# Hybrid encoder layer on eight cores: another order of the first loads, first matrices cast on the chip, later squares tied to tiles ahead, and own matrices in 14 pieces

## What was changed

- The conditioning vector comes as one row; TensorE spreads it over the partitions by a product with ones. `w_mod1` is packed so that each of its 8 pieces has a shift block and its scale block, and `modc` is finished four blocks at a time. All of this still stands ahead of the first `hT` in VectorE's program.
- `Wv` and `Wk` are loaded as f32 by SP's queue; ScalarE casts `Wv`, VectorE casts `Wk` in four parts. SP's list of first loads is interleaved.
- The edge rows become a tile of 32 rows, tile 4; the two halo tiles become tiles 33 and 34, and their transposes stand in steps 6 and 7. Their mask is applied to the halo's products.
- Norm work has events of its own (`n1`: square, sum, factor; `n2`: scale on ScalarE or VectorE), so that tiles 5 to 11 are squared in step 0 (12 to 15 in step 1); before, step 0 also did tiles 8 to 15. GpSimd scales all but the 11 tiles named in `ON_ACT` and `ON_DVE`.
- In steps 1 to 3 the transposes of the next step stand behind `v`, in pairs in places. The later `w_mod2` blocks start one step later.
- The own matrices come in 14 pieces, two a step in steps 3 to 9.

```diff
+EDGE, HALO = 4, (33, 34)
+ON_ACT, ON_DVE = (1, 3, 4, 5, 7, 33, 34, 41), (6, 8, 10)
...
+def normed(S, i):
+
+    special = {1: [[12], [13], [14], [15]], 2: [[16, 17], [18], [19], [20]], 3: [[21], [22], [23], [24, 25]],
+               5: [[30], [31], [32, 33], [34]], 6: [[35], [36], [37], [38]], 7: [[39, 40], [41], [42], [43]]}
+    if S in special:
+        return special[S][i]
+    return [g for g in [10 + 4 * S + i if S < 5 else 12 + 4 * S + i] if g < NG]
+
+
...
+def with_norms(order):
+    L = []
+    for key in order:
+        L.append(key)
+        if key[0] == "v" and key[1]:
+            L += [("n1", g) for g in normed(*key[1:])]
+        if key[0] == "k" and key[1]:
+            L += [("n2", g) for g in normed(*key[1:]) if g in ON_ACT + ON_DVE]
+    return L
+
+
 def order_a():
-    L = [("xt", 0, i) for i in range(4)]
-    for i in range(4):
-        L += [("v", 0, i), ("xt", 1, i)]
-    L += [("hx", i) for i in range(4)] + [("k", 0, i) for i in range(4)]
+    L = [("xt", 0, i) for i in range(4)] + [("hx", 0)] + [("v", 0, 0), ("v", 0, 1), ("v", 0, 2), ("n1", 5), ("v", 0, 3), ("n1", 6)]
+    L += [("k", 0, 0), ("n2", 5), ("n2", 6), ("n1", 7), ("k", 0, 1), ("n1", 8), ("n2", 7), ("n2", 8), ("k", 0, 2),
+          ("n1", 9), ("xt", 1, 0), ("xt", 1, 1), ("k", 0, 3), ("n1", 10), ("xt", 1, 2), ("xt", 1, 3), ("n2", 10), ("n1", 11)]
     for S in range(1, 12):
         for i in range(4):
-            L += [("xt", S + 1, i), ("v", S, i)] + lagged(S, i) + [("k", S, i)]
+            ts = [i] if S > 3 else [(), (), (0, 1), (2, 3)][i] if S < 3 else [(), (0, 1), (2,), (3,)][i]
+            xts = [("xt", S + 1, t) for t in ts]
+            if S > 3:
+                L += xts + [("v", S, i)] + lagged(S, i) + [("k", S, i)]
+            else:
+                L += [("v", S, i)] + lagged(S, i) + xts + [("k", S, i)]
+            if (S, i) in ((6, 3), (7, 0)):
...
-                        pe.wait_ge(s_w["v"], 16)
+                        pe.wait_ge(s_w["v"], 1)
...
-                    if S == 0:
-                        pe.wait_ge(s_w["k"], 16)
+                if S == 0:
+                    pe.wait_ge(s_w["k"], j + 1)
                 if j == 0 and kind == "q" and S == 12:
-                    pe.wait_ge(s_w["own"], 64)
+                    pe.wait_ge(s_w["own"], 16 * 14)
...
+            pe.wait_ge(s_ini, 1)
+            pe.wait_ge(s_silc, 1)
+            for half in range(2):
+                ins = pe.matmul(pairs[0][:, half, :], lhsT=one1, rhs=scrow[0:1, half * 512:half * 512 + 512], start=True, stop=True)
+            ins.then_inc(s_mm["hx"], 1)
...
         def _(act):
-            for p in range(4):
+            act.wait_ge(s_ini, 2)
+            act.activation(out=st_ring[7][:, 3:4], in_=mhalf[:, 0:1], func=AF.Silu)
+            for p in (1, 3):
                 act.dma_start(out=wp_ring[p], in_=w_mod1[p]).then_inc(s_wp[p], 16)
             act.wait_ge(s_crow, 16)
-            act.activation(out=scrow, in_=scrow, func=AF.Silu).then_inc(s_silc, 1)
+            act.activation(out=scrow[0:1, :], in_=scrow[0:1, :], func=AF.Silu).then_inc(s_silc, 1)
+            act.wait_ge(s_mm["hx"], 1)
+            act.copy(out=scrow.rearrange("p (a b) -> p a b", a=2), in_=pairs[0]).then_inc(s_silc, 1)
...
+            def n1(key):
+                square(key[1])
+
+            def n2(key):
+                if key[1] in ON_ACT:
+                    scale(key[1])
...
-                if S == 0:
-                    square(8 + i)
-                    scale(8 + i)
-                elif 12 + 4 * S + i < NG:
-                    square(12 + 4 * S + i)
...
-            for g in range(8):
-                square(g)
-                if g >= 5:
-                    scale(g - 1)
-            scale(7)
-            act.wait_ge(s_const, 16 * 4)
-            act.activation(out=esink, in_=esink, func=AF.Exp).then_inc(s_silc, 1)
-            def hx(key):
-                square(12 + key[1])
-                scale(12 + key[1])
+            square(0)
+            square(1)
+            scale(1)
+            square(2)
+            square(3)
+            scale(3)
+            square(EDGE)
+            scale(EDGE)
+            act.wait_ge(s_crow, 32)
+            act.copy(out=Wv, in_=wv_f).then_inc(s_w["v"], 1)
+            act.wait_ge(s_const, 32)
...
+            def mod_first(i):
+                for c in range(4 * i, 4 * i + 4):
+                    gemv(c)
+                shift_scale, bias = (t[:, 0:16].rearrange("p (a b) -> p a b", a=2)[:, :, 2 * i:2 * i + 2] for t in (modc, bmod_c))
+                lo, hi = 2 * i, 2 * i + 2
+                dve.wait_ge(s_gemv, 4 * i + 4)
+                dve.tensor_tensor(out=shift_scale, in0=shift_scale, in1=bias, op=ALU.add).then_inc(s_mod, 1)
+                dve.wait_ge(s_mod, 2 * i + 1)
+                dve.scalar_tensor_tensor(out=modc[:, 8 + lo:8 + hi], in0=modc[:, 8 + lo:8 + hi], scalar=1.0, in1=g1_c[:, lo:hi], op0=ALU.add,
                                          op1=ALU.mult).then_inc(s_mod, 1)
-                dve.wait_ge(s_mod, n + 2)
+                dve.wait_ge(s_mod, 2 * i + 2)
...
+                    dve.wait_ge(s_halo, 1)
+                    edge(0)
+                    dve.wait_ge(s_wkf, 16)
+                    for j in range(4):
+                        dve.tensor_copy(out=Wk[:, :, j * 128:(j + 1) * 128], in_=wk_f[:, :, j * 128:(j + 1) * 128]).then_inc(s_w["k"], 1)
+                    return
...
+            def n2(key):
+                g = key[1]
+                if g in ON_DVE:
+                    dve.wait_ge(s_rs, 2 * g + 2)
+                    dve.wait_ge(s_xs, g)
+                    dve.tensor_scalar(out=xs_ring[g % 8], in0=x_ring[x_slot[g]], scalar1=st_ring[g % 8][:, 2:3], scalar2=None,
+                                      op0=ALU.mult).then_inc(s_xs, 1)
...
+                c = 16 + 3 * (S - 2) + i
+                if S >= 2 and i < 3 and c < 48:
                     gemv(c)
                     if c == 47:
-                        mod_done(False)
-                if i == 3:
-                    if S >= 2:
-                        edge(S)
-                    if S == 8:
-                        dve.tensor_tensor(out=hTh, in0=hTh, in1=bc(hm_t.unsqueeze(1), [128, 8, 384]), op=ALU.mult).then_inc(s_halo, 1)
+                        mod_rest()
+                if i == 3 and S:
+                    edge(S)
...
-            dve.wait_ge(s_silc, 1)
-            for c in range(16):
-                gemv(c)
-            dve.wait_ge(s_const, 16 * 4)
-            dve.wait_ge(s_ini, 8)
-            mod_done(True)
+            dve.wait_ge(s_silc, 2)
+            dve.wait_ge(s_const, 32)
+            dve.wait_ge(s_ini, 9)
+            for i in range(4):
+                mod_first(i)
...
-                if 4 <= g < 16:
+                if g in ON_ACT + ON_DVE:
                     return
-                if g == 16:
-                    pool.wait_ge(s_xs, 16)
+                if g and g - 1 in ON_ACT + ON_DVE:
+                    pool.wait_ge(s_xs, g)
                 pool.tensor_scalar(out=xs_ring[g % 8], in0=x_ring[x_slot[g]], scalar1=st[:, 2:3], scalar2=None, op0=ALU.mult).then_inc(s_xs, 1)
 
             def v(key):
                 S, i = key[1:]
-                if S == 0:
-                    norm(8 + i)
-                elif 12 + 4 * S + i < NG:
-                    norm(12 + 4 * S + i)
-                if i == 3:
-                    if S == 2:
-                        pool.wait_ge(s_gemv, 16)
-                        pool.dma_start(out=Wkava, in_=w_kava).then_inc(s_w["own"], 16)
-                        pool.dma_start(out=Wqa, in_=w_qa).then_inc(s_w["own"], 16)
-                    if S == 3:
-                        pool.dma_start(out=Wo, in_=w_o).then_inc(s_w["own"], 16)
-                        pool.dma_start(out=Wq, in_=w_q).then_inc(s_w["own"], 16)
+                if 3 <= S < 10 and i % 2 == 0:
+                    load_own(2 * (S - 3) + i // 2)
+
+            def load_own(j):
+
+                if j == 0:
+                    pool.wait_ge(s_gemv, 16)
+                if j < 2:
+                    m = slice(4 * j, 4 * j + 4)
+                    pool.dma_start(out=Wkava[:, m, :], in_=w_kava[:, m, :]).then_inc(s_w["own"], 16)
+                else:
+                    W, src = ((Wqa, w_qa), (Wo, w_o), (Wq, w_q))[(j - 2) // 4]
+                    m = slice(2 * ((j - 2) % 4), 2 * ((j - 2) % 4) + 2)
+                    pool.dma_start(out=W[:, m, :], in_=src[:, m, :]).then_inc(s_w["own"], 16)
...
-            pool.wait_ge(s_gemv, 8)
-            pool.dma_start(out=Wv, in_=w_v).then_inc(s_w["v"], 16)
-            for g in range(4):
+            for g in range(5):
                 norm(g)
-            pool.wait_ge(s_gemv, 14)
-            pool.dma_start(out=Wk, in_=w_k).then_inc(s_w["k"], 16)
-            for g in range(4, 8):
-                norm(g)
-
-            def hx(key):
-                norm(12 + key[1])
+            pool.wait_ge(s_w["v"], 1)
+            for t in vaug_ring[0:3]:
```

(100 more changed lines are left out.)

153 lines of the change are left out of this document (78 added, 75 removed).

## The computation

```python
mod = jax.nn.silu(c) @ w_mod + b_mod
shift1, scale1, gate1, shift2, scale2, gate2 = jnp.split(mod, 6, axis=-1)
hmix = rms_norm(x, g_norm1) * (1.0 + scale1) + shift1
q_a, k_a, v_a, q_m, k_m, v_m, o_m, gates = jnp.split(hmix @ w_in, IN_SPLITS, axis=-1)
att = rms_norm(banded_attention(q_a, k_a, v_a, sink), g_attn_out)
q_m, k_m = silu(centred_dwconv([q_m, k_m], conv_w, conv_b))       # 3 taps
h_m = rms_norm(mlstm(q_m, k_m, v_m, i_f, f_f) + flip(mlstm(flip(...))), g_mlstm_out)
h_m = jax.nn.sigmoid(o_m) * h_m
x = x + gate1 * (jnp.concatenate([att, h_m], axis=-1) @ w_out)
hff = rms_norm(x, g_norm2) * (1.0 + scale2) + shift2
gte, up = jnp.split(hff @ w_ffn_in, 2, axis=-1)
x = x + gate2 * ((jax.nn.silu(gte) * up) @ w_ffn_out)
return rms_norm(x, g_final)
```

## The kernel as it stood

| | before |
|---|---|
| median of 3 runs | 1309.17 us (1306.25 to 1316.39) |
| the profiled execution, its time | 1306.96 us |
| its span (slowest core) | 1305.4 us; the 8 cores 1286.9 to 1305.4 us |
| PE / DVE / ACT / POOL busy | 84% / 49% / 44% / 34% of the span |
| bytes moved, mean | 168.79 MB, 129 GB/s |

### Its profile

One profiled execution on the slowest core, in us unless ns is written; L12 is line 12 of the kernel. 1 busy time (PEld: TensorE's weight loads), 2 busy tenths in 40 slices (PEclk: granted clock), 3 DMA queues, 4 the chain that ended last, 5 costly groups with the idle time before them and its releaser, 6 DMA issues.

```text
span 1305.4 us, 26890 instructions; the slowest of 8 cores (1286.9 to 1305.4 us)
## 1 busy us (share of the span) xinstructions
PE 1093.4 (84%) x9376; PEld 807.1 (62%) x9376; DVE 638.6 (49%) x1257; ACT 574.7 (44%) x1147; POOL 446.5 (34%) x450
## 2 busy tenths in 40 slices
PE   0259978898988788787559878899999999999996
PEld 0147767787665445454355545678686867768683
DVE  3437768978564255445687656322233322222231
ACT  2267667766554555555556656312131312212120
POOL 1515766776542201000156645113131212313102
PEclk9989989999999899899969989899999999999998
DMA  9974885452399778634678766401010100101000
GB/s 288 233 242 147 213 231 187 162 169 76 101 136 160 112 153 128 138 71 174 193 250 257 245 234 195 210 1 66 1 66 2 65 33 33 66 1 66 1 34 33
DMA packets 47411, 168.79 MB, mean 129 GB/s; under 512 B 5296, under 2 KB 13232, under 8 KB 44336
## 3 DMA queue, kind: packets, MB, share of 16 engines
q1 hardware_dynamic: 40656, 126.81, 28.8%
q0 software_dynamic: 4752, 24.53, 14.0%
q10 hardware_dynamic: 1872, 15.73, 3.5%
HBM read 162.06 MB, written 46.82 MB: 160 GB/s over the span
## 4 chain that ended last, share of the span: by engine, by line
PE 58%; DMA 11%; DVE 10%; issue 9%; ACT 7%; POOL 3%; SPq 1%; DVEq 0%; ACTq 0%; POOLq 0%
PE psum L944 24%; PE psum L966 12%; PE psum L637 5%; DMA x<-xp 4%; DMA x_s<-xb 3%; PE psum L725 2%; PE psum L617 2%; PE psum L712 2%; DVE cv L1401 2%; PE psum L620 2%; DMA m_t<-m 2%; DMA qT_s<-qT_own 2%; POOL xs L1810 2%; ACT cv L1069 1%; ACT xs L990 1%
## 5 line engine op out<-in xcount | busy, mean ns | idle before, releaser
L944 PE MATMUL psum<-hfT,Wfi 128*128 128x256 bf16 x2816 | 314.0, 274 | 2.4 <-DVE hfT L1714 2.4
L944 PEld LDWEIGHTS psum<-hfT,Wfi 128*128 128x128 bf16 x2816 | 276.2, 98 | 37.6 <-issue 3.1
L1750 DVE TENSOR_TENSOR gu<-psum,sg 128x256 bf16<-128x256 f32 x176 | 73.9, 424 | 211.1 <-ACT sg L1313 209.6
L1313 ACT ACTIVATE sg<-psum 128x256 f32<-128x256 f32 x176 | 66.7, 384 | 241.1 <-PE psum L944 240.0
L1810 POOL TENSOR_SCALAR xs<-x,st 128x1024 f16<-128x1024 f32 x55 | 158.1, 2875 | 9.7 <-POOL st L1804 9.7
L966 PE MATMUL psum<-Wfo,gu 128*128 128x512 bf16 x704 | 153.3, 379 | 0.0
L637 PE MATMUL psum<-hT,Wk 128*128 128x258 bf16 x1024 | 128.7, 281 | 8.8 <-DVE cv L1404 6.3
L966 PEld LDWEIGHTS psum<-Wfo,gu 128*128 128x128 bf16 x704 | 68.9, 98 | 81.4
L637 PEld LDWEIGHTS psum<-hT,Wk 128*128 128x128 bf16 x1024 | 100.1, 100 | 24.7 <-issue 9.6
L1970 POOL TENSOR_TENSOR xb<-tt,xb 128x1024 f32<-128x1024 f32 x12 | 28.1, 2346 | 227.2 <-DVE tt L1773 227.2
L603 PE MATMUL psum<-ident_h,xs 128*128 128x128 f16 x512 | 42.6, 232 | 70.1 <-POOL xs L1810 50.4
(11 more groups left out here) (246 smaller groups left out, 1836.8 us busy)
## 6 DMA issues: line engine op xcount, KB each, us to landing
x<-xp SPq DMA_DIRECT2D x67, 512.0 KB, 4.8
wm<-w_mod SPq DMA_DIRECT2D x32, 512.0 KB, 4.0
wfi_s<-w_fi POOLq DMA_DIRECT2D x16, 704.0 KB, 17.5
Wfi<-wfi_s ACTq DMA_DIRECT2D x7, 1408.0 KB, 9.3
xb<-xp SPq DMA_DIRECT2D x16, 512.0 KB, 4.7
out<-oo SPq DMA_DIRECT2D x16, 512.0 KB, 2.9
x_s<-xb SPq DMA_DIRECT2D x13, 512.0 KB, 6.0
Wfo<-wfo_s SPq DMA_DIRECT2D x2, 2816.0 KB, 15.2
```

The costliest lines, as they stand in the source:

```text
L944: ins = pe.matmul(banks[m % 4][:, half * 256:(half + 1) * 256], lhsT=Wfi[kc][:, c0:c0 + 128], rhs=hfT_ring[gi % 2][:, kc, :], start=(kc == ...
L1313: act.activation(out=sg_ring[m % 3], in_=banks[m % 4][:, 0:256], func=AF.Silu).then_inc(s_sg, 1)
L1750: dve.tensor_tensor(out=gu[f], in0=banks[m % 4][:, 256:512], in1=sg_ring[m % 3], op=ALU.mult).then_inc(s_gu, 1)
```

## Forecast, written ahead of the run

The span was taken as a start bound by loads, then row steps, attention, scan and FFN in order, so early savings carry through. 1309 - 24 (start) - 8 (own matrices) + 4 (back) = 1281 us, 8 in 10 between 1267 and 1297.

## Timing with the edit

New time over old: 1.0035, so close to no change.

The changed kernel took 1317.2 us (median of 20 runs; the kernel before beside it 1309.96 us). The ratio is 1.0035, with a 95% interval of 1.0019 to 1.0051: some 5 us slower, where 28 us faster was forecast. The medians are over all executions and differ by 7.2 us; every ratio here leaves out the slow ones, in which the cores of one die ran at a lower clock.

A forecast was written before the change was run, and what follows sets the result against it.

The forecast's parts named there:

- The start: Before step 1: w_mod1's last piece lands at 44 us, step 1 opens near 77 instead of 101.5, 24 us less.
- The own matrices: Own-matrix loads, which held tile loads 16.5 and 20.7 us, spread over seven steps and should hide: 8 us less.
- What comes back: Allowance of 4 us against the gains: two pieces a step beside tiles and w_mod2, GpSimd's scaling, norms held back.
- GpSimd's tile-by-tile scaling: Named as the next limit in steps 1 to 3; part of the 4 us allowed back, no size of its own.
- the common order: Said to hold norms back; part of the 4 us allowed back, no size of its own.
- ScalarE's work up to 95 us: Before step 1: TensorE's waits for halo and edge norming, and for squares of tiles 12 to 15, leave the path.

## Review

### Why the prediction was wrong

The prediction said 1281 us (1267 to 1297), 87% for faster by over 1%; measured were 1317.2 us beside 1310.0 for the kernel before, a ratio of 1.0035.

**The main cause.** The change lets TensorE start 17 us earlier, but not the supply of tiles that it then needs. A tile has to be squared by ScalarE and given its factor and scaled, mostly by GpSimd, before TensorE can transpose it. Before, ScalarE squared and scaled tiles while TensorE waited for step 1, so that step 1 opened at 101.5 us with all four tiles of step 2 and the first of step 3 ready at 95.5. After, step 1 opens at 84.1 us with the second tile of step 2 ready at 85.1 and the last at 92.6, and GpSimd needs 4.0 to 5.6 us for each that follows. The last tile of step 3 was scaled at 114.9 us instead of 118.4 and that of step 5 at 153.7 instead of 154.9 (core 7), so the early start was spent. Steps 1 to 3 took 71.5 us instead of 53.9: on core 7 some 10 us more of TensorE's waits, and 7.6 us more for nearly the same products, with a granted clock of 0.91 for 1.00.

The test was to square and scale only 32 of 1024 columns of each tile from tile 13 on, in a kernel that also had buffers of its own for the two halo tiles, the transposes of steps 2 and 3 ahead of the value products, and three tiles squared earlier. It took 1289.8 us (0.9843 of the kernel before), with the loads whole, and steps 1 to 3 took 59.7 us. The same buffers and transposes with only GpSimd's scaling halved had given 0.9995, so the rest of the tiles' work was worth 1.5%. The cut to 32 columns brought the kernel before only to 0.9954. With the cut in both the changed one is 1.1% ahead (0.9% without one long execution), where it was 0.35% behind. That 1.1% holds the early start together with the pieces of the own matrices, the new buffers and the new order; no run separates them. Nor is it shown how much of the gain is tiles that come sooner and how much is ScalarE and GpSimd being free for their other work.

**The start, forecast at 24 us.** The key products of step 0 came at 65.9 us for 84.0, and step 1 opened at 84.1 where 77 was the forecast, so 17 us were won. The prediction let the last piece of the modulation land at 44 us and `hT` begin at 47. The piece came at 48.3, behind a wait of 9.79 us for the piece before it and with `Wv` queued ahead of both, and `hT` began at 51.4 as before. From there to step 1 it took 32.8 us where 30 was forecast.

**The own matrices, forecast at 8 us.** The direction held and the size came to about half. Steps 4 and 5 went from 47.9 to 42.2 us by the medians of the cores (from 50.3 to 41.6 on core 7). With four loads put back into the changed kernel step 4 took 27.3 for 23.3 us, a tile's load of 21.47 us stood in the chain of waits, and the kernel went to 1.0064 of the kernel before, so the pieces alone are worth 4 us in the step and 0.3% in the time, with intervals that touch. The tiles' work has a share in these steps as well: in the kernel before, cutting it to 32 columns took step 4 from 27.4 to 23.3 us on core 1, with the own matrices still in four loads. The Trainium skill, "DMA: Bandwidth & Descriptors", section "Issuing engines are not separate DMA queues", says that loads issued by different engines share the same 16 DMA engines and interleave; that agrees with these loads of GpSimd's queue holding a tile of SP's.

**What comes back, forecast at 4 us.** This is the step that decided the outcome: it was 17.6 us in steps 1 to 3 and 11.2 in step 6, about 29 in all. The prediction named GpSimd's tile-by-tile scaling and the common order as dangers and gave no source for their price. The trace of the kernel before could have priced them: 2.85 us for a scaling and about 1.2 us for its factor and the gap are 16 us for four tiles, nearly a whole step of 17 to 19 us. In steps 2 and 3 the changed kernel supplies five tiles each, which is at least 20 us. In the kernel before TensorE already waited 0.5 us for the last tile of step 3, so there was no stock of tiles that an earlier start could use. The prediction also took ScalarE's work up to 95 us for something that leaves the path, while that work was what let the steps behind it run at 17 to 19 us.

**What the cut does not bring back.** Of the 17.6 us, the cut to 32 columns and the new order brought 11.8 back. Of the other 5.8 us, 4.4 are in step 1. In the changed kernel TensorE waited 2.41 us there for the last `hT` of step 2. Its transposes now stand in pairs late in the step, and VectorE's dot products for the later modulation lie between their `hT`, which is the likely reason. In the cut kernel it waited 2.5 us at that place for the tiles of step 3. In step 2 of the changed kernel it waited 1.8 us twice for other work of VectorE. With the transposes of steps 2 and 3 moved ahead of the value products and GpSimd's scaling halved, these waits were gone and TensorE waited 11 us for tiles instead.

**Step 6.** The two halo tiles now stand in the stream, and tile 38, which the next step's first transposes need, is squared in the last event of step 6; they waited 4.41 us for it. With buffers of their own for the halo and tile 38 squared one event earlier that wait was gone, the step took 31.3 us for 34.8, and the kernel 0.9991 of the kernel before where the changed kernel takes 1.0035 of it. With squares and scalings cut to 32 columns, and the halo's transposes and scalings still whole, the step took 24.3. So it is the supply again and not the halo's transposes and scalings that stretches it; the 7 us between 31.3 and 24.3 are not split between squares, scaling and order.

**Single causes that were tried and do not carry it.** Halving GpSimd's scaling alone gave 0.4% in the changed kernel and nothing in the kernel before. Moving eight tiles to ScalarE cost 0.5% more. Transposes ahead of `v` again in steps 2 and 3, with the halved scaling and the halo buffers, gave 0.9995. The supply is a loop of square, factor, scaling and order, and one cut link leaves the others.

**Left open.** From the first key product of step 15 to the first product of the FFN (at 807 to 834 us, not near 900) the cores of one kernel differ, with the same code in both kernels: 247.7 to 256.9 us in the kernel before and 253.6 to 261.2 in the changed one. The core with the longest span of the changed kernel has 261.2 us there and that of the kernel before 250.7. No run here tells whether the change has a part in that.

### What to carry to other kernels

When an engine that waited is let go earlier, list what the other engines did during that wait: work that was hidden there has to be done somewhere, and if it feeds the freed engine the head start lasts only until the stock runs out. Price the supply chain per step (here four tiles at 4.1 us or more are a whole step of 17 us) before counting any idle time ahead of it as a gain. And to test such a loop, make the whole of it nearly free in both kernels, since cutting one link shows little.

### What the runs showed of the hardware

Short waits cost more than their length where the granted clock fell behind them. In the changed kernel, core 7, TensorE waited 1.83 and 3.06 us within 6 us of each other in step 6; the windows there go from the level of 2.4 GHz to that of 1.2:

```profile
200.00:206.00 6.00, 4.17 (x40) 3.18 (x38) 4.82 (x8) 5.82 (x11) 1.47 (x4) 1.00 0.75 184
206.00:210.00 4.00, 0.94 (x10) 0.85 (x9) 3.48 (x7) 3.82 (x7) 3.41 (x2) 0.78 0.83 228
210.00:214.00 4.00, 4.00 (x24) 2.97 (x23) 0.68 (x4) 0.20 (x1) 3.67 (x4) 0.50 0.69 208
```

```profile
210.00 3.64 PE L686 MATMUL psum<-hT,Wk 128*128 128x258 bf16 x16
```

These 16 products took 3.64 us where they take 1.92 at full clock. In the kernel before, a wait of 2.50 us in the same place left the clock at 1.00 (core 7):

```profile
215.23 0.61 PE L659 MATMUL psum<-vaug,kw 128*128 128x129 bf16 x8 [2.50 <-DVE hT L1370]
215.69 1.92 PE L637 MATMUL psum<-hT,Wk 128*128 128x258 bf16 x16
```

The length of the wait alone does not decide it. Behind a single wait of 2.41 us at the opening of step 2 in the changed kernel (core 1) the same 16 products took 2.91 us:

```profile
106.31 2.91 PE L686 MATMUL psum<-hT,Wk 128*128 128x258 bf16 x16
```

The Trainium skill, "TensorE: Matmul & The Clock Gate", section "What's actually happening", says that the throttled state is the default and that activity releases it; the fall behind the waits agrees.

GpSimd needs 2.85 us to scale one tile of 128x1024 from f32 to f16, and VectorE 0.75 us for the same work (tile 10 in the changed kernel, core 7):

```profile
84.31 0.75 DVE L1453 TENSOR_SCALAR xs<-x,st 128x1024 f16<-128x1024 f32 x1
```

The Trainium skill, "GPSIMD Engine Reference", section "4.1 Engine selection", has GpSimd at roughly line rate for elementwise work with one input. Here it took 3.8 times as long as VectorE, and the measurement decides.
